# Hybrid decoder block on eight cores: block masks, weight splits and last-level products of the chunked inverse in another order

## What was changed

On GpSimd the four `key_roots` come one weight tile earlier. Two late low parts (tiles NM and NM+1) are made by VectorE instead of GpSimd. Those of NM+2 and NM+3 come earlier in GpSimd's order, one before `blocks_between`, one before the fourth `decay_weights`. The masks of the first chunk of each batch are four VectorE instructions in `blocks_start` instead of four of GpSimd. In each batch `halves_x` and `halves_y` become `halves(x, y)`, which issues by turns, head by head, the x products of one chunk and the y products of the chunk before; in the later batches `v_new` and `state_delta` of the recurrence lie between these calls.

```diff
@@ GpSimd
-                if t >= NM - 5:
-                    key_roots(t - (NM - 5))
+                if NM - 6 <= t < NM - 2:
+                    key_roots(t - (NM - 6))
...
             decay(0)
-            w_lo_sub(NM)
             rk_tri(1)
-            blocks_of_8(0)
             decay(1)
             decay_weights(2)
-            w_lo_sub(NM + 1)
             rk_tri(2)
             blocks_of_8(1)
             decay(2)
             pool.wait_ge(s_e, 2 * NB)
             blocks_of_8(2)
+            w_lo_sub(NM + 2)
+            pool.wait_ge(s_wlo, NM + 3)
             for cc in BATCHES[0]:
                 blocks_between(cc)
-            pool.wait_ge(s_proj, NM)
             for n in range(NB):
                 g.memset(Um[n][:, :, :], 0.0).then_inc(s_zero, 1)
+            w_lo_sub(NM + 3)
             decay_weights(3)
-            w_lo_sub(NM + 2)
             rk_tri(3)
-            w_lo_sub(NM + 3)
             decay(3)
...
-            for cc in BATCHES[1]:
+            for cc in BATCHES[1][1:]:
                 blocks_of_8(cc)
...
-            for cc in BATCHES[2]:
+            for cc in BATCHES[2][1:]:
                 blocks_of_8(cc)
@@ ScalarE
             def first_batch():
                 batch = BATCHES[0]
+                w_hi_copy(NM + 2)
                 step_copies(batch, P2_COPY)
                 values(0)
-                w_hi_copy(NM + 2)
...
-                step_copies(batch, X6_COPY)
+                step_copy(batch[0], X6_COPY)
                 v_new(r0 + 2)
+                step_copies(batch[1:], X6_COPY)
@@ VectorE
+            def w_lo_sub(t):
+                dve.wait_ge(s_whi, t + 1)
+                v.tensor_tensor(w_lo[slot(t)][:, :, :], w_raw[slot(t)][:, :, :],
+                                w_hi[slot(t)][:, :, :].bitcast(F32),
+                                ALU.subtract).then_inc(s_wlo, 1)
...
             def blocks_start(cc):
...
-                dve.wait_ge(*masked(cc, 0))
+                if p == 0:
+                    dve.wait_ge(s_na, 2 * cc + 2)
+                    for q in range(NQ):
+                        r = quarter(q)
+                        last = v.tensor_tensor(Xq[p][r, :, :], NA[p][r, :, r],
+                                               m8[r, :].unsqueeze(1).to_broadcast([Q, HEADS, Q]),
+                                               ALU.mult)
+                    ch.link(last)
+                else:
+                    dve.wait_ge(*masked(cc, 0))
...
             def first_batch():
                 batch = BATCHES[0]
+                w_lo_sub(NM)
                 key_products(0)
+                blocks_start(0)
+                w_lo_sub(NM + 1)
                 kv_conv(NKV - 1)
                 key_products(1)
-                blocks_start(0)
...
             def later_batch(n):
-                key_products(batch[0])
                 if n == 1:
                     own_sums_read()
+                key_products(batch[0])
+                blocks_start(batch[0])
                 rhs(r0)
                 key_products(batch[1])
-                blocks_start(batch[0])
@@ TensorE
+            def halves(x, y=None):
+                if x is not None:
+                    pe.wait_ge(s_uh, x + 1)
+                    pe.wait_ge(s_th, x + 1)
+                if y is not None:
+                    pe.wait_ge(*copied(y, X6_COPY))
+                    pe.wait_ge(s_um, NQ * (y + 1))
                 for h in range(HEADS):
+                    if x is not None:
+                        p = POS[x]
+                        last_x = block(bank(x), P // 2, 2 * Q * h, NA[p][0:P // 2, h, P // 2:],
+                                       Th[p][0:P // 2, h, :], 2 * Q)
+                    if y is not None:
+                        last_y = block(bank(y), 0, 2 * Q * h, Xh[POS[y]][P // 2:, h, :],
+                                       Um[y % RING][P // 2:, h, P // 2:], 2 * Q)
...
@@ TensorE, first_batch
                 decay_args(4)
+                halves(0)
                 small_project(LATE[3], half[1])
-                each(halves_x, batch)
+                halves(1, 0)
                 values(2)
-                each(halves_y, batch)
+                halves(2, 1)
+                halves(None, 2)
@@ TensorE, later_batch
-                each(halves_x, batch)
+                halves(batch[0])
                 v_new(r0 + 2)
-                each(halves_y, batch)
+                halves(batch[1], batch[0])
                 state_delta(r0 + 2)
+                for x, y in zip(batch[2:], batch[1:]):
+                    halves(x, y)
+                halves(None, batch[-1])
```

More of the change, by code:

```diff
@@ L513, in masked @@
         def masked(cc, step):
-            return s_msk, NQ * in_order(cc, step, 2)
+            batch = BATCHES[BATCH[cc]]
+            done = 2 * batch[0] - BATCH[cc] + (POS[cc] if step == 0 else len(batch) + POS[cc])
+            return s_msk, NQ * done
         def drained(kind, cc, gr):
@@ L757, in blocks_of_8 @@
             def blocks_of_8(cc):
+                assert POS[cc]
                 pool.wait_ge(s_na, 2 * cc + 2)
@@ L2043, in quarters_y @@
                 last.then_inc(s_xmm[POS[cc]], 1)
[L2045 to L2048, removed]
-                for h in range(HEADS):
[L2050 to L2060, removed]
+            def halves(x, y=None):
[5 more added lines that the diff above has]
+                    pe.wait_ge(s_um, NQ * (y + 1))
+                for h in range(HEADS):
+                    if x is not None:
[5 more added lines that the diff above has]
+                                       Um[y % RING][P // 2:, h, P // 2:], 2 * Q)
+                if x is not None:
+                    last_x.then_inc(s_xmm[POS[x]], 1)
+                if y is not None:
+                    last_y.then_inc(s_xmm[POS[y]], 1)
             def each(do, batch, *a):
```

## The computation

```python
# per layer: adaLN RMSNorm -> one projection w_in -> pool mixer | gated DeltaNet (6 heads of 128)
q, k, v = silu(causal_conv4(qkv)); q, k l2-normalised
g = cumsum(log decay) per chunk;  decay = exp(g_i - g_j) where i >= j
lower = where(i > j, (k * beta) @ k.T * decay, 0)
u, w = solve(eye + lower, [v * beta, k * beta * exp(g)])     # triangular, unit diagonal
for each chunk:                                              # the recurrence
    v_new = u - w @ state
    o     = (q * exp(g)) @ state + (q @ k.T * decay) @ v_new
    state = state * exp(g_last) + (k * exp(g_last - g)).T @ v_new
# then grouped norm, output projection w_out, residual, and SwiGLU FFN with residual, final RMSNorm
```

## The kernel as it stood

| | |
|---|---|
| median of 3 runs | 581.82 us (580.52 to 588.9) |
| profiled execution | 583.36 us; span of its slowest core 581.8 us |
| spans of the eight cores | 565.1 to 581.8 us |
| busy: PE, PEld, DVE, ACT, POOL | 499.8, 416.0, 360.7, 215.9, 292.5 us |
| chain that ended last | PE 45%, DVE 14%, DMA 11%, issue 11%, POOL 11%, ACT 6% |

### One profiled run, no edit

How to read it: one execution, slowest core, us unless ns; L and a number is a source line. 1 busy time by engine, 2 the same in 40 slices (tenths; PEclk the granted TensorE clock), 3 DMA queues, 4 the chain that set the end, 5 groups by cost and what they waited for, 6 DMA issues and landing times.

```text
span 581.8 us, 13253 instructions; the slowest of 8 cores (565.1 to 581.8 us)
## 1 busy us (share of the span) xinstructions
PE 499.8 (86%) x5169; PEld 416.0 (71%) x5169; DVE 360.7 (62%) x583; ACT 215.9 (37%) x311; POOL 292.5 (50%) x241
## 2 busy tenths in 40 slices
PE   0989999999799996977799977898798889999873
PEld 0568678888687785867689867797686378787762
DVE  1688438678966887555445446846534469945663
ACT  4355341423240332530424221413233159456731
POOL 7455523311441577688865485515132703653682
PEclk9999978999999999877875778969979989999997
DMA  8998234445465855011000000000399276999820
GB/s 240 327 310 272 80 88 135 133 145 159 139 210 167 264 166 162 2 44 45 4 3 1 2 4 4 4 1 3 108 300 378 112 237 198 347 328 314 356 74 36
DMA packets 18369, 85.86 MB, mean 148 GB/s; under 512 B 2116, under 2 KB 2820, under 8 KB 13060
## 3 DMA queue, kind: packets, MB, share of 16 engines
q1 hardware_dynamic: 17312, 83.43, 43.8%
q10 hardware_dynamic: 772, 1.51, 0.7%
q0 software_dynamic: 224, 0.08, 0.2%
HBM read 84.49 MB, written 0.52 MB: 146 GB/s over the span
## 4 chain that ended last, share of the span: by engine, by line
PE 45%; DVE 14%; DMA 11%; issue 11%; POOL 11%; ACT 6%; SPq 1%; DVEq 0%; POOLq 0%; ACTq 0%
PE ps L1926 7%; PE ps L1821 7%; DMA w_raw<-w_in 6%; PE ps L2002 4%; DVE g_lo L1674 3%; PE ps L2021 3%; PE ps L2240 3%; PE ps L1867 3%; POOL w_lo L713 3%; PE ps L1787 2%; POOL Xq L752 2%; DMA g_raw<-w_gu 2%; DMA hn_f<-x_t 2%; PE ps L2267 2%; POOL d_lo L858 2%
## 5 line engine op out<-in xcount | busy, mean ns | idle before, releaser
L713 POOL TENSOR_TENSOR w_lo<-w_raw,w_hi 128x1024 fp32r<-128x1024 f32 x26 | 67.6, 2614 | 100.0 <-ACT w_hi L910 99.8
L858 POOL TENSOR_TENSOR d_lo<-d_raw,d_hi 128x2048 fp32r<-128x2048 f32 x11 | 58.5, 5323 | 65.5 <-ACT d_hi L1019 65.5
L1674 DVE TENSOR_TENSOR g_lo<-g_raw,g_hi 128x2048 fp32r<-128x2048 f32 x20 | 60.0, 3027 | 21.4 <-ACT g_hi L1014 21.4
L910 ACT ACTIVATE w_hi<-w_raw 128x1024 fp32r<-128x1024 f32 x26 | 27.6, 1062 | 95.8 <-DMA w_raw<-w_in 95.8
L1821 PE MATMUL ps<-hn_hi,w_lo 128*128 128x512 f32 x160 | 54.4, 422 | 2.3 <-POOL w_lo L713 2.3
L1821 PE MATMUL ps<-hn_lo,w_hi 128*128 128x512 f32 x160 | 50.9, 400 | 0.0
L1821 PE MATMUL ps<-hn_hi,w_hi 128*128 128x512 f32 x160 | 50.6, 398 | 0.0
L1244 DVE SCALAR_TENSOR_TENSOR acc<-ps,cols,acc 128x1023 f32<-128x1023 f32 (+2 forms) x36 | 46.1, 1282 | 3.8
L1313 DVE SCALAR_TENSOR_TENSOR ada_acc<-ada_w,cols,ada_acc 128x1024 f32<-128x1024 f32 x28 | 43.1, 1541 | 8.2 <-DMA ada_w<-w_ada 5.6
L1014 ACT ACTIVATE g_hi<-g_raw 128x2048 fp32r<-128x2048 f32 x20 | 37.9, 1919 | 18.7 <-DMA g_raw<-w_gu 18.7
L2240 PE MATMUL ps<-g_lo,h2n_hi 128*128 128x512 f32 x88 | 34.8, 395 | 5.0 <-DVE g_lo L1674 4.3
(11 more groups left out here) (291 smaller groups left out, 1209.1 us busy)
## 6 DMA issues: line engine op xcount, KB each, us to landing
g_raw<-w_gu SPq DMA_DIRECT2D x22, 1024.0 KB, 10.1
ada_w<-w_ada SPq DMA_DIRECT2D x32, 512.0 KB, 5.2
w_raw<-w_in SPq DMA_DIRECT2D x26, 512.0 KB, 6.5
d_raw<-w_down SPq DMA_DIRECT2D x11, 1024.0 KB, 7.1
ada_mw<-w_adam SPq DMA_DIRECT2D x8, 1024.0 KB, 13.7
hn_f<-x_t SPq DMA_DIRECT2D x8, 512.0 KB, 10.2
wo<-w_out SPq DMA_DIRECT2D x1, 4096.0 KB, 16.6
gate_m<-b_ada ACTq DMA_DIRECT2D x1, 512.0 KB, 4.0
```

The costliest lines, as they stand in the source:

```text
L713: g.tensor_tensor(w_lo[slot(t)][:, :, :], w_raw[slot(t)][:, :, :], w_hi[slot(t)][:, :, :].bitcast(F32), ALU.subtract).then_inc(s_wlo, 1)
L858: g.tensor_tensor(d_lo[j % DS][:, :, :], d_raw[j % DS][:, :, :], d_hi[j % DS][:, :, :].bitcast(F32), ALU.subtract).then_inc(s_dlo, 1)
L910: a.activation(w_hi[slot(t)][:, :, :], w_raw[slot(t)][:, :, :], ACT.Copy).then_inc(s_whi, 1)
L1674: v.tensor_tensor(g_lo[h % GS][:, :, :], g_raw[h % GS][:, :, :], g_hi[h % GS][:, :, :].bitcast(F32), ALU.subtract).then_inc(s_glo, 1)
```

## Expected

No single engine was taken to bound the kernel; TensorE waits for GpSimd's handovers. Savings of 3.2 + 3.5 + 2.5 + 3 + 1.5 = 13.7 us, less 0.8 us, gave 569 us, 8 times in 10 between 561 and 577.

## On the chip

Change in run time: +1.1%.

| | before | changed |
|---|---|---|
| median | 581.17 us (4 runs, 579.38 to 588.9) | 586.54 us (4 runs, 583.18 to 589.33) |
| profiled execution | 583.36 us | 589.33 us |
| span of the slowest core, mean of the eight spans | 581.8, 572.0 us | 587.7, 574.3 us |

The ratio is 1.0109, 95% interval 1.0064 to 1.0154: the change makes the kernel slower by about 1.1%, against a forecast of 569 us. All ratios here use undisturbed runs alone; the medians include a few disturbed ones.

What follows compares the result with a forecast made beforehand.

Steps and rivals of the forecast that it cites:

- The root: Last full weight tile: GpSimd's root moves ahead of an earlier tile, into idle time, saving about 3.2 us.
- The first batch: First batch: GpSimd loses two low parts and one chunk's masks, so TensorE's waits for masked blocks shrink, saving 3.5 us.
- a later low part: First batch: TensorE's later wait of 2.7 us for a low part goes, saving 2.5 us.
- a delay of the convolution: First batch: VectorE's last convolution and key products start later; 0.8 us taken off for what VectorE's longer order delays.
- The halves: All three batches: x and y products of two chunks, issued by turns, can overlap on TensorE, saving 3 us.
- The masks of chunks 3 and 6: Later batches: these masks on VectorE relieve a GpSimd that both batches wait for, saving 1.5 us.
- My way to the other side: Each batch waits for VectorE, products don't overlap, only the root counts, less some 6 us: 585 us; slower by over 2%: 0.05.

## Review

### Why the prediction was wrong

I forecast 569 us from savings of 13.7 us in four steps; the kernel became slower, 586.5 us against 581.2, a ratio of 1.011. The main cause is the masks of chunk 0 on VectorE, ahead of its last convolution. With this one call moved behind the convolution, everything else of the change kept, the kernel takes 0.988 of the time before (0.978 to 0.998); with those masks given back to GpSimd, 0.998 (0.993 to 1.003).

- **The root, 3.2 us saved.** This step failed in its sign. I took GpSimd's time ahead of the earlier tile for idle, because GpSimd does wait there; but it waits for weights, and once they land TensorE is waiting too. The first root, 3.3 us long, now delays the low part at 201 us, TensorE waits 3.0 us there on the slowest core, and at the last tile the wait passes from GpSimd (4.1 us on the slowest core) to the adaLN sums of VectorE (1.6 us). From 195 to 245 us the waits stayed as long as a mean of the cores, 4.1 and 4.2 us, but behind the new one the granted clock falls to 0.50 for 3.4 us on four of eight cores. The first decay arguments start 2.3 us later. In the five kernels with the roots moved they start at 239.2 to 240.2 us, in the three with the roots in their old place at 236.9 to 237.4. How much of the 2.3 us is the clock and how much the waits stays open.
- **The first batch, 3.5 us saved, and 2.5 us for a later low part.** Of the waits that I named, the one for a low part (2.7 us) went, but the one for masked blocks grew from 3.5 to 5.7 us. I had also set this saving against 7.3 us of such waits counted up to 400 us, of which only 3.5 lie in the first batch. What failed above all is the price of VectorE's new work, which I named as a delay of the convolution and then put at 0.8 us. VectorE starts its last convolution behind four masks of 4.88 us, two steps on the block and a low part: 7.8 us later than before as a mean of the cores, 5.5 us of it made here. The same masks take 1.40 us where GpSimd is idle. The exponential and the key products of chunk 2 hang on that convolution, so TensorE waits 2.7 us for it and then those 5.7 us for the blocks. From the first decay arguments to the fourth the kernel lost 2.7 us where I had counted 6.0 saved. The 2.5 us that the low part was to save were lost too: the next decay weights stand behind a low part that waits 5.1 us for ScalarE, and TensorE waits up to 3.8 us for them. Whether one low part stands ahead of the masks between blocks or behind them makes no difference (1.0106 against 1.0109).
- **The halves, 3 us saved.** The mechanism was right: x and y products of two chunks take 1.55 us together where one set takes 1.5. The size was off, as put into the kernel before alone this part measures 1.001 (0.997 to 1.005). In the first batch TensorE then waits 0.8 us for the uncovered copy and 2.2 us for squares of late q tiles on ScalarE, so nothing comes through there; in the third batch the trace has 39.5 us against 41.9.
- **The masks of chunks 3 and 6, 1.5 us saved.** These masks are cheap, 0.35 us each. In the second batch they gave more than forecast: from the fourth decay arguments to its end five kernels with them take 83.0 to 84.0 us, three without them 87.1 to 88.8. But VectorE works in order: in the third batch the key products of chunk 7 come behind the masks of chunk 6, TensorE waits 3.3 us for its blocks where it waited 1.6, and the batch takes 44.4 us, against 39.9 with the masks back on GpSimd. What this step had wrong is that it took both batches alike. With these masks and VectorE's order as before the kernel takes 0.9965 of the time before, 1.4% less than the changed one; the traces, in which 5.4 us lost stand against 4.5 won, don't show why.
- **My way to the other side** had VectorE as what each batch waits for, which came true in the first and third batch, and products that don't overlap, which didn't. It also let the root count as a saving. So its 585 us is near the measured time partly by luck.

Left open: the single ratios don't add up. Masks of chunk 0 (1.3%), roots (0.9%) and late masks (1.4%) sum to 3.6%, more than the loss of 1.1%. Each of these is a difference of two ratios that are known to 0.4 to 0.5%, so to about 0.7%, and all share the changed kernel's ratio, which rests on four executions at another time. What the two low parts on VectorE give or take by themselves was not tried.

### What to carry to other kernels

Before work moves to another engine, look at what stands behind it there in order, not only at that engine's busy share: here one call, moved behind a convolution that other engines waited for, turned 1.1% lost into 1.2% won. The same move can win in one stage and lose in the next, so judge it stage by stage. Idle time of a helper engine ahead of a transfer is no free place, since the work lands in front of whoever waits for the same transfer. Price an instruction on VectorE from a stretch in which GpSimd does what it will do beside it.

### What the runs showed of the hardware

- The mask, a VectorE instruction with both inputs in SBUF, is slow beside a working GpSimd. On 32x192 it takes 0.35 us with GpSimd idle (both later batches, all eight cores), 0.65 us beside GpSimd's masks of 0.58 us, and 1.53 us beside GpSimd's instructions of 1.58 us. So here each mask lasts about as long as the GpSimd instruction that it meets. The key products beside them, with one input in PSUM, keep their 0.56 us.
- The Trainium skill, page "SBUF — State Buffer", section "Who interferes with whom", says that a VectorE instruction with two SBUF inputs contends with a GpSimd instruction that reads SBUF; the trace agrees, with 0.35 us for a mask alone and 1.53 us beside GpSimd. The same section says, of VectorE's two-port modes, that whoever issues first holds the shared pair for the whole instruction. The masks behave as if this held for them too, 1.53 us beside 1.58; the runs don't show that this is the reason.
- Products of 64x64 on different halves of rows and columns run side by side when they are issued by turns: 24 records in 1.55 us at a granted clock of 0.50, the lower of the two levels, against 12 in 1.5 us. The Trainium skill, "TensorEngine Tiling (Array Packing)", section "Key Properties", says that different tiles can execute matmuls in parallel; the trace agrees, with 1.55 us for both.
- Behind TensorE's wait at 200 us the granted clock stood at 0.50 for 3.4 us on four of eight cores, after waits of 2.0 to 3.0 us; two cores with waits of 3.0 and 3.2 us stayed at 1.00. With the waits of the kernel before, at most 1.7 us there, it stayed at 1.00 on all eight.
- Where else the granted clock stands at 0.50 differs from core to core in the same program: core 7 of the changed kernel ran its first halves at the higher level and core 0 at the lower, and the mean over the span goes from 0.913 to 0.942 in one execution, with spans from 564.1 to 587.7 us. A gain of 2 us is hard to see in the slowest of eight such cores.
